# The bias of the expert matmuls from two copies of its table, two banks at a time

## Chip, core and metric

One core of one Trainium2 chip runs the whole kernel. The metric is the device time of one execution in microseconds (us). PE is the matrix engine (TensorE), PEld its weight loads, DVE the vector engine, ACT the scalar engine, POOL is GpSimd, SP is the engine whose queue issues most transfers.

## What is computed

A block of three token mixers (differential attention, a chunkwise matrix memory, cross-attention) adds its result to the stream `h` of 512 tokens by 1024 values. Behind it stands a feed-forward layer of 32 experts, of which each token uses 4. The part that matters here, cut down:

```python
def moe_ffn(xn, router_w, router_b, w_gate_up, b_gate_up, w_down, b_down):
    logits = (xt @ router_w) + router_b
    top_v, top_i = lax.top_k(logits, TOP_K)              # 4 of 32 experts
    top_w = jax.nn.softmax(top_v, axis=-1)
    ...                                                   # tokens sorted by expert
    h = lax.ragged_dot(xs, w_gate_up, group_sizes) + b_gate_up[e_sorted]
    gate, up = h[:, :D_FF], h[:, D_FF:]
    gate = jnp.minimum(gate, SWIGLU_LIMIT)
    up = jnp.clip(up, -SWIGLU_LIMIT, SWIGLU_LIMIT)
    a = (up + 1.0) * (gate * jax.nn.sigmoid(SWIGLU_ALPHA * gate))
    y = lax.ragged_dot(a, w_down, group_sizes) + b_down[e_sorted]
    ...                                                   # times top_w, summed per token
```

All inputs are float32. `D_FF` is 1024, so `b_gate_up` has 2048 values for each of 32 experts.

## The kernel before

The stages run one after the other: `stage_prep`, `stage_da` (attention), `stage_ca`, `stage_ml`, `stage_mix` (it ends with the output projection, the norm and the router), and `stage_moe`, the experts, from about 1090 us to the end. A product of two float32 matrices is made of three matmuls of the rounded type `R32`: each operand is split into a rounded part (`hi`, made by ACT) and the rest (`lo`, made by DVE), and `unit` (L2133 to L2142) issues hi x hi, hi x lo and lo x hi for each of four blocks of 128 rows.

In `stage_moe` each expert handles 128 gathered tokens. Its weights come as twelve units of 1 MB (positions 0 to 11): eight for the first product, four (`DOWN`, 4 to 7) for the second. SP loads a unit into `moe_raw` as soon as PE has used the one that stood there (`s_use`), ACT rounds it into one of six `moe_hi` buffers, DVE subtracts into `moe_lo`, PE multiplies. The first product fills four banks `Hb[0]` to `Hb[3]` of 512 columns, one call of `up(pe, n, par, j, places)` for each: it waits, issues one matmul that puts the bias row into the bank (L2160), and then two units, 24 matmuls of 128 rows by 512 columns. The second product is `down`; `turn_x` transposes the gathered tokens (8 transposes, L2150), `turn_a` half of the activations (4 transposes, L2191).

The order on PE for one expert is written out by hand in `turn` (L2331 on): `up` for bank 0, `turn_a` for the last half of the expert before, `up` for bank 1, `down` of the expert before, `turn_a` for the first half of this one, `up` for bank 2, `turn_x` for the next expert, `up` for bank 3. So bank 0 follows ordinary matmuls, banks 1, 2 and 3 follow transposes.

The bias matmul takes as moving operand `K.moe_bias`, a table of 128 rows and 2048 columns: rows 0 to 31 the rounded biases of the 32 experts, rows 32 to 63 what the rounding left over, rows 64 to 127 zeros. Its stationary operand `sel[par]` (128 x 128, made by POOL in `bias_row` from a column of `moe_pick`) holds ones in the rows n and 32 + n of expert n and zeros elsewhere, so that each token's row gets that expert's bias.

The table is built in `stage_mix`: SP loads `b_gu` twice into `braw` (L1644 to L1648, the first two of fifteen loads of constants that count on `s_c`; four loads of expert weights follow them in the queue), DVE adds 1 to the `up` part (L1933), ACT rounds the 64 rows into `moe_bias` (L1833), DVE subtracts for rows 32 to 63 (L1951) behind its four additions `add(0, t)` (L1939), and POOL clears rows 64 to 127 (L1871) before its wait for the constants and its cast of the selector (L1875).

The attention stage multiplies the two 64-row halves of each head's queries and keys in plain float32 (L391), the first from rows 0 to 63 and the second from rows 64 to 127, into two banks:

```python
for c in range(2):
    nc.tensor.matmul(Sb[i % 2][c][:, 0:n], qT[par][c * DH:(c + 1) * DH, i * P:(i + 1) * P],
                     kT[par][c * DH:(c + 1) * DH, 0:n], start=True, stop=True).then_inc(s_S, 1)
```

Of the kernel before, what the change touches and what calls it, by code (L numbers as in the profile page):

```python
# [1536 lines left out]
def stage_mix(K, ctx):  # L1537
# [40 lines left out]
    def unit(q, off):  # L1578
# [5 lines left out]
    rt = lambda name, at, n, dt=F32, parts=P: K.place("rt_" + name, n, r0 + 4 * at, dt, parts)  # L1584
    hnT = [rt(f"hnT{i}", i * D, D) for i in range(2)]
    G = [rt(f"spots{h}", at, 8 * P)[:].rearrange("p (k t r) -> p k t r", k=TOPK, t=2) for h, at in enumerate((4096, 0))]
    braw = rt("braw", 2048, 2 * FF, parts=64)
    R = rt("told", 2048, 16 * 3 * NE)[:].rearrange("p (k t f e) -> p k t f e", k=TOPK, t=TT, f=3)
    oh = rt("oh", 3584, 16 * NE)[:].rearrange("p (k t e) -> p k t e", k=TOPK, t=TT)
    gf, combT, bdn = rt("gf", 4096, D), rt("combT", 4096, S, parts=NE), rt("bdn", 5120, D, parts=NE)  # L1590
# [14 lines left out]
         "out_units", "out_units_hi", "out_units_lo", "const", "sumsq", "rstd", "hn", "hn_stored", "hnT", "hnT_kept",  # L1605
         "logits", "chosen", "places", "shifted", "exp", "told", "spots", "listed", "first", "blocks", "offsets",
         "shares", "sharesT", "bias_up", "bias_hi", "moe_hi", "moe_lo"))
    CONSTS = 15 * 16
    b_k = lambda a, n=2: a.unsqueeze(1).broadcast_to([P, TOPK, n, NE])
    b_t = lambda a, n=2: a.unsqueeze(1).broadcast_to([P, n, NE])  # L1610
    b_e = lambda a: a.unsqueeze(2).broadcast_to([P, 2, NE])
# [5 lines left out]
    with nc.Block(no_gpsimd_drain=True) as block:  # L1617
        @block.sync
        def _(sp):


            def pairs(q):
                for i in range(RING):
                    sp.wait_ge(s_y if i % 2 else s_g, q * 2 + (i // 2 - 1))
                    refill(K, sp, q + Q0, i)
            with sp.Fori(1, CA0 // RING + 1) as q:
                pairs(q)

            sp.wait_ge(s_y, KT)
            sp.dma_start(h1, A["x"].rearrange("(t p) d -> p t d", p=P)).then_inc(s_x, 16)  # L1630
            with sp.Fori(CA0 // RING + 1, ML0 // RING + 1) as q:
                pairs(q)
            sp.wait_ge(s_y, 2 * KT)
            sp.dma_start(wx.rearrange("p (u n) -> p u n", u=4),
                         A["w_units"][4 * Q0 + OUT0 + 4:4 * Q0 + OUT0 + 8].rearrange("u p n -> p u n")).then_inc(s_wx, 16)
            with sp.Fori(0, 2) as it:
                for u in range(12):
                    s = it * 4 + u // 3
                    if u % 3 == 1:
                        sp.wait_ge(s_half, s + 1)  # L1640
                    else:
                        sp.wait_ge(s_y if u % 3 else s_g, s + (2 * KT + 1))
                    refill(K, sp, *unit(it * 3 + (ML0 // RING + 1 + Q0), u))
            for dst, name in ((braw[0:NE, :], "b_gu"), (braw[NE:2 * NE, :], "b_gu"), (gf[:], "g_ffn"), (rw[:], "rw"),  # L1644
                              (rbias[:], "rb"), (rev[:], "rev"), (eb[:], "eb"), (tri[:], "tri"), (iota[:], "iota"),
                              (tokf[:], "tokf"), (lim[:], "lim"), (bdn[:], "b_dn"), (K.rec[:], "rec"),
                              (K.orec[:], "orec"), (K.moe_pick[:], "pick")):
                sp.dma_start(dst, A[name]).then_inc(s_c, 16)  # L1648
            for u in range(4):
                sp.dma_start(K.moe_raw[u][:], A["w_moe"][u]).then_inc(K.s_moew[u], 16)  # L1650
            sp.dma_start(K.lists.rearrange("(p r) f -> p (r f)", p=P), A["fill"]).then_inc(K.s_fill, 16)
            sp.dma_start(K.over, A["ove"]).then_inc(K.s_fill, 16)
            for t in range(TT):
                sp.wait_ge(s_hn, t + 1)
                sp.dma_start(K.hn_d[t * P:(t + 1) * P, :], hn[:, t, :]).then_inc(s_hd, 16)
            for u in (8, 9, 10, 11, 4, 5, 6, 7):
                sp.wait_ge(s_o, 2 * TT)
                sp.dma_start(K.moe_raw[u][:], A["w_moe"][u]).then_inc(K.s_moew[u], 16)
# [131 lines left out]
        @block.scalar  # L1790
        def _(act):
            chain = Chain(act, K.chains["act"])

            def sigmoid(s, par, col):
                act.wait_ge(s_sg, START - 1 + s)
                chain(nc.scalar.activation(bg[par][:], K.col("b_gate", 0, 24)[:, ds(col, 1)], ACT.Copy))
                act.wait_ge(s_g, s + 1)
                act.wait_ge(s_m, START - 1 + s)
                nc.scalar.activation(sg[par][:], gb[par][:], ACT.Sigmoid, bias=bg[par][:]).then_inc(s_sg, 1)

            act.wait_ge(K.s_yda, 16)
            for k in range(KT):
                tile_hi(YDA, k)
            for kind, nxt, first in ((0, YCA, 0), (1, YML, KT // 2)):
                if kind:
                    act.wait_ge(s_y, KT)
                with act.Fori(first, first + KT // 2) as it:
                    for i in range(2):
                        unit_hi(K, act, *unit(it + Q0, 2 * i + 2))
                        unit_hi(K, act, *unit(it + Q0, 2 * i + 3))  # L1810
                        tile_hi(nxt, it * 2 + (i - 2 * first))
                        sigmoid(it * 2 + i, i, it * 2 + i)
                    chain.restart()
            act.wait_ge(s_y, 2 * KT)
            for k in range(KT, 2 * KT):
                tile_hi(YML, k)
            with act.Fori(0, 2) as it:
                for i in range(4):
                    for n in range(3):
                        unit_hi(K, act, *unit(it * 3 + (ML0 // RING + Q0), 3 * i + 2 + n))  # L1820
                    sigmoid(it * 4 + (2 * KT + i), i % 2, it * 4 + (2 * KT + i))
                    act.wait_ge(s_add, START + KT + it * 4 + (i + 1))
                    tile_hi(MIX, it * 4 + i)
                chain.restart()
            for g in range(2, 4):
                unit_hi(K, act, *unit(OUT0 // RING + Q0, g))
            act.wait_ge(s_y, 3 * KT)
            act.wait_ge(s_wx, 16)
            for u in range(4):
                w = slice(u * 1024, (u + 1) * 1024)  # L1830
                nc.scalar.activation(wxh[:, w], wx[:, w], ACT.Copy).then_inc(s_xhi, 1)
            act.wait_ge(s_b1, 1)
            nc.scalar.activation(K.moe_bias[0:64, :], braw[:], ACT.Copy).then_inc(s_bh, 1)  # L1833

            def keep_hnT(t):
                act.wait_ge(s_tr, t + 1)
                if t >= 2:
                    act.wait_ge(s_lg, t - 1)
                for i in range(2):
                    op = nc.scalar.activation(hnT[t % 2][:, i * 512:(i + 1) * 512], K.banks[4 + t % 2 * 2 + i][:], ACT.Copy)  # L1840
                op.then_inc(s_trk, 1)

            def moe_hi(u):
                act.wait_ge(K.s_moew[u], 16)
                act.wait_ge(s_o, TT)
                nc.scalar.activation(K.moe_hi[u][:], K.moe_raw[u][:], ACT.Copy).then_inc(s_mhi, 1)

            for t in range(TT):
                act.wait_ge(s_h, TT + t + 1)
                nc.scalar.activation(hn[:, t, :], h1[:, t, :], ACT.Square, accum_out=ss[:, t:t + 1]).then_inc(s_ss, 1)  # L1850
                if t:
                    keep_hnT(t - 1)
                if t < 3:
                    moe_hi(t)
            keep_hnT(3)
            for h in range(2):
                act.wait_ge(s_ex, h + 1)
                nc.scalar.activation(ex[:, :, H[h]], ex[:, :, H[h]], ACT.Exp).then_inc(s_exd, 1)
                if h == 0:
                    moe_hi(3)  # L1860
            act.wait_ge(s_cbT, 1)
            nc.scalar.activation(combT[:], K.banks[4][0:NE, :], ACT.Copy)

        @block.gpsimd
        def _(pool):
# [2 lines left out]
            chain = Chain(pool, K.chains["pool"])  # L1868
            pool.wait_ge(s_m, START + 3 * KT)
            pool.wait_ge(s_add, START + 2 * KT)  # L1870
            chain(nc.gpsimd.memset(K.moe_bias[64:P, :].bitcast(F32), 0.0))  # L1871
            chain(nc.gpsimd.memset(K.moe_Xg[:], 0.0))
            pool.wait_ge(s_c, CONSTS)
            for e in range(2):
# [18 lines left out]
        def _(dve):  # L1893
# [54 lines left out]
            for t in range(TT):  # L1948
                add(0, t)
            dve.wait_ge(s_bh, 1)  # L1950
            nc.vector.tensor_tensor(K.moe_bias[NE:2 * NE, :], braw[NE:2 * NE, :], K.moe_bias[NE:2 * NE, :].bitcast(F32),  # L1951
                                    ALU.subtract)

            def normed(t):
                dve.wait_ge(s_rs, t + 1)
# [99 lines left out]
def stage_moe(K, ctx):  # L2055
# [97 lines left out]
    def up(pe, n, par, j, places):  # L2153

        if j == 0:
            pe.wait_ge(s_XTl, n + 1)
            pe.wait_ge(s_sel, n + 1)
        if j % 2 == 0 and not (isinstance(n, int) and n == 0):
            pe.wait_ge(s_a, n * 2 + (j // 2 - 1))
        nc.tensor.matmul(Hb[j][:], sel[par][:], K.moe_bias[:, j * HF:(j + 1) * HF], start=True, stop=False)  # L2160
        for half in range(2):
            done, pos, ring = places[half]
            unit(pe, done, pos, ring, Hb[j], XTh[par], XTl[par], 4 * half, False, half == 1)
# [475 lines left out]
def layouts(x, mem, attn_norm_g, w_in, b_gate, da_q_norm_g, da_k_norm_g, da_lambda_q1, da_lambda_k1,  # L2639
# [85 lines left out]
    out["b_gu"] = np.asarray(b_gate_up)[0].reshape(NE, 2, 2, HF).transpose(0, 2, 1, 3).reshape(NE, 2 * FF)  # L2725
    out["b_dn"] = np.asarray(b_down)[0]
    pick = np.zeros((P, NE), np.float32)
    pick[np.arange(2 * NE), np.arange(2 * NE) % NE] = 1.0
    out["pick"] = pick
    fill = np.zeros((LROWS, 4), np.int32)  # L2730
    fill[:, 0] = FAR
# [16 lines left out]
```

## Time and profile before

| | us |
|---|---|
| median of 3 runs (2265.37 to 2269.64) | 2266.33 |
| profiled execution | 2267.04 |
| its span, first to last instruction | 2265.2 |
| PE busy in the span | 2200.0 |
| DVE busy | 1577.4 |
| ACT busy | 1303.7 |
| POOL busy | 301.6 |

The span is the stretch from the first to the last instruction of the profiled execution. A timeline row has the start and the length of a piece in us; with xN several records of one kind are merged, and the length goes from the start of the first to the end of the last. Matmuls overlap each other, since their ends include the way through the array: what counts is the step from one start to the next.

### The profile page before, as it was taken

What the parts mean: (1) busy time and instruction counts of PE and PEld (TensorE: products, weight loads), DVE (VectorE), ACT (ScalarE), POOL (GpSimd) and SP (SyncE); (2) the same over time, 40 slices, a digit from 0 to 9 for tenths busy, and PEclk for the clock granted to TensorE, in tenths of its full rate; (3) what the DMA queues carried; (4) which work ended last, traced back from release to release, by engine and by line L of the source; (5) the groups of instructions that cost most, each with busy time, mean ns of one, the idle gap of its engine ahead of it and who ended that gap; (6) DMA issues with size and microseconds to landing.
All of it is one profiled execution on the core that took longest, in us unless ns stands there. A gap on an engine that the chain in (4) does not pass through costs nothing.

```text
span 2265.2 us, 30275 instructions
## 1 busy us (share of the span) xinstructions
PE 2200.0 (97%) x10198; PEld 1783.0 (79%) x10198; DVE 1577.4 (70%) x1697; ACT 1303.7 (58%) x1528; POOL 301.6 (13%) x398
## 2 busy tenths in 40 slices
PE   6999899999999999998899999999999999999998
PEld 6888676776767888887678888888888888888886
DVE  5777454754344334345598988889888898988886
ACT  5556443443223333233287777777777777777774
POOL 3333100202220000000111010110101111011110
PEclk8999999999999999998699999999999999999999
DMA  4110332321113334344599999999999999999993
GB/s 184 57 56 28 103 112 76 137 62 32 47 47 103 100 132 132 101 124 185 217 351 365 376 365 366 365 365 359 371 364 366 360 368 369 368 369 370 366 364 127
DMA packets 89011, 515.71 MB, mean 228 GB/s; under 512 B 15108, under 2 KB 16132, under 8 KB 38184
## 3 DMA queue, kind: packets, MB, share of 16 engines
q1 hardware_dynamic: 79448, 498.05, 59.2%
q0 software_dynamic: 9216, 16.81, 3.1%
q8 instruction: 35, 0.57, 0.1%
q14 instruction: 24, 0.20, 0.0%
q10 hardware_dynamic: 288, 0.09, 0.0%
HBM read 508.59 MB, written 23.33 MB: 235 GB/s over the span
## 4 chain that ended last, share of the span: by engine, by line
PE 67%; DVE 1%; issue 0%; DMA 0%; ACT 0%; POOL 0%; POOLq 0%; DVEq 0%; ACTq 0%
PE bank L2139 15%; PE bank L2141 15%; PE bank L2140 15%; PE bank L1671 5%; PE bank L1672 5%; PE bank L1673 5%; PE bank L2160 1%; PE bank L2150 1%; PE bank L2191 1%; PE bank L1708 1%; PE bank L1710 1%; PE bank L1709 1%; PE bank L2175 1%; DVE moe_lo L2130 0%; PE bank L1735 0%
## 5 line engine op out<-in xcount | busy, mean ns | idle before, releaser
L2130 DVE TENSOR_TENSOR moe_lo<-moe_raw,moe_hi 128x2048 fp32r<-128x2048 f32 x382 | 855.0, 2284 | 11.3 <-ACT moe_hi L2123 10.3
L2123 ACT ACTIVATE moe_hi<-moe_raw 128x2048 fp32r<-128x2048 f32 x380 | 728.7, 1920 | 166.4 <-PE bank L2141 160.4
L2139 PE MATMUL bank<-moe_hi,moe_XTh 128*128 128x512 f32 x1024 | 404.3, 395 | 0.0
L2140 PE MATMUL bank<-moe_lo,moe_XTh 128*128 128x512 f32 x1024 | 404.1, 395 | 0.0
L2141 PE MATMUL bank<-moe_hi,moe_XTl 128*128 128x512 f32 x1024 | 403.7, 394 | 0.0
L168 ACT ACTIVATE unit_hi<-unit_raw 128x1024 fp32r<-128x1024 f32 x116 | 122.2, 1059 | 236.0 <-DMA unit_raw<-in_w_units 229.4
L174 DVE TENSOR_TENSOR unit_lo<-unit_raw,unit_hi 128x1024 fp32r<-128x1024 f32 x116 | 146.1, 1265 | 160.7 <-ACT unit_hi L168 160.2
L2141 PEld LDWEIGHTS bank<-moe_hi,moe_XTl 128*128 128x128 f32 x1024 | 193.5, 189 | 44.6
L2140 PEld LDWEIGHTS bank<-moe_lo,moe_XTh 128*128 128x128 f32 x1024 | 193.4, 189 | 44.4
L2139 PEld LDWEIGHTS bank<-moe_hi,moe_XTh 128*128 128x128 f32 x1024 | 193.9, 189 | 40.3
L2139 PE MATMUL bank<-moe_hi,moe_aTh 128*128 128x512 f32 x512 | 199.5, 390 | 0.5 <-DVE moe_lo L2130 0.5
L2141 PE MATMUL bank<-moe_hi,moe_aTl 128*128 128x512 f32 x512 | 199.5, 390 | 0.0
L2140 PE MATMUL bank<-moe_lo,moe_aTh 128*128 128x512 f32 x512 | 199.2, 389 | 0.0
L2289 POOL DMA_INDIRECT out<-moe_y,moe_LS x32 | 51.6, 1611 | 735.4 <-ACT moe_y L2261 735.4
L2139 PEld LDWEIGHTS bank<-moe_hi,moe_aTh 128*128 128x128 f32 x512 | 96.2, 188 | 20.8 <-DVE moe_lo L2130 0.7
L2141 PEld LDWEIGHTS bank<-moe_hi,moe_aTl 128*128 128x128 f32 x512 | 96.1, 188 | 20.2
L2140 PEld LDWEIGHTS bank<-moe_lo,moe_aTh 128*128 128x128 f32 x512 | 96.1, 188 | 20.0
L1671 PE MATMUL bank<-yH,unit_hi 128*128 128x512 f32 x256 | 100.0, 391 | 0.0
L1673 PE MATMUL bank<-yH,unit_lo 128*128 128x512 f32 x256 | 99.7, 389 | 0.0
L1126 PE MATMUL bank<-xnH,unit_hi 128*128 128x512 f32 x232 | 95.8, 413 | 3.4 <-ACT ml_xm L1289 3.4
L352 PE MATMUL bank<-da_slab_hi,xnH 128*128 128x384 f32 x256 | 91.7, 358 | 5.5 <-DVE da_slab_lo L631 5.5
L1127 PE MATMUL bank<-xnH,unit_lo 128*128 128x512 f32 x232 | 91.8, 396 | 0.0
(364 smaller groups left out, 3646.2 us busy)
## 6 DMA issues: line engine op xcount, KB each, us to landing
moe_raw<-in_w_moe SPq DMA_DIRECT2D x384, 1024.0 KB, 7.0
unit_raw<-in_w_units SPq DMA_DIRECT2D x116, 512.0 KB, 3.5
da_slab<-in_w_qkv SPq DMA_DIRECT2D x8, 1536.0 KB, 6.9
x_sb<-in_x SPq DMA_DIRECT2D x4, 512.0 KB, 5.4
yda_d<-y_daT SPq DMA_DIRECT2D x1, 2048.0 KB, 6.3
y_daT<-in_blocks_qk SPq DMA_DIRECT2D x1, 2048.0 KB, 10.2
y_daT<-yda_d SPq DMA_DIRECT2D x1, 2048.0 KB, 8.0
y_daT<-in_x SPq DMA_DIRECT2D x1, 2048.0 KB, 8.7
```

Source lines behind the costliest of these rows:

```text
L168: K.nc.scalar.activation(K.whi[:, i, :], K.wraw[:, i, :], ACT.Copy).then_inc(K.s_whi, 1)
L174: K.nc.vector.tensor_tensor(K.wlo[:, i, :], K.wraw[:, i, :], K.whi[:, i, :].bitcast(F32), ALU.subtract).then_inc(K.s_wlo, 1)
L1126: nc.tensor.matmul(out, K.whi[:, i, w], K.xnH[:, k, :], start=(k == 0), stop=False)
L1127: nc.tensor.matmul(out, K.wlo[:, i, w], K.xnH[:, k, :], start=False, stop=False)
L1671: nc.tensor.matmul(bank[:], whi[:, i, w], hi[:, x], start=(k0 + k == 0), stop=False)
L1672: nc.tensor.matmul(bank[:], whi[:, i, w], xl, start=False, stop=False)
L1673: mm = nc.tensor.matmul(bank[:], wl, hi[:, x], start=False, stop=(k0 + k == depth - 1))
L2123: nc.scalar.activation(HI[ring(n, pos)][:], RAW[pos][:], ACT.Copy).then_inc(s_hi, 1)
L2130: nc.vector.tensor_tensor(LO[pos][:], RAW[pos][:], HI[ring(n, pos)][:].bitcast(F32), ALU.subtract).then_inc(s_lo, 1)
L2139: nc.tensor.matmul(bank[:], xh[:, x], HI[ring][:, w], start=start and k == 0, stop=False)
L2140: nc.tensor.matmul(bank[:], xh[:, x], LO[pos][:, w], start=False, stop=False)
L2141: mm = nc.tensor.matmul(bank[:], xl[:, x], HI[ring][:, w], start=False, stop=stop and k == 3)
```

## The change

The table of biases is written twice, in rows 0 to 63 and again in rows 64 to 127. SP loads `b_gu` four times instead of two, ACT rounds 128 rows instead of 64, DVE subtracts for rows 32 to 63 and for rows 96 to 127, POOL's clearing of the lower half goes, and `moe_pick` gets ones for all four groups of 32 rows. In `up`, the even banks now issue two bias matmuls in a row: rows 0 to 63 for bank j and rows 64 to 127 for bank j + 1. The odd banks issue none. The count of bias matmuls stays at four per expert.

```diff
@@ stage_mix
-    braw = rt("braw", 2048, 2 * FF, parts=64)
+    braw = rt("braw", 2048, 2 * FF)
-    CONSTS = 15 * 16
+    CONSTS = 17 * 16
-            for dst, name in ((braw[0:NE, :], "b_gu"), (braw[NE:2 * NE, :], "b_gu"), (gf[:], "g_ffn"), (rw[:], "rw"),
+            for i in range(P // NE):
+                sp.dma_start(braw[i * NE:(i + 1) * NE, :], A["b_gu"]).then_inc(s_c, 16)
+            for dst, name in ((gf[:], "g_ffn"), (rw[:], "rw"),
-            nc.scalar.activation(K.moe_bias[0:64, :], braw[:], ACT.Copy).then_inc(s_bh, 1)
+            nc.scalar.activation(K.moe_bias[:], braw[:], ACT.Copy).then_inc(s_bh, 1)
-            chain(nc.gpsimd.memset(K.moe_bias[64:P, :].bitcast(F32), 0.0))
-            nc.vector.tensor_tensor(K.moe_bias[NE:2 * NE, :], braw[NE:2 * NE, :], K.moe_bias[NE:2 * NE, :].bitcast(F32),
-                                    ALU.subtract)
+            for rows in (slice(NE, 2 * NE), slice(3 * NE, 4 * NE)):
+                nc.vector.tensor_tensor(K.moe_bias[rows, :], braw[rows, :], K.moe_bias[rows, :].bitcast(F32), ALU.subtract)
@@ stage_moe, up
-        nc.tensor.matmul(Hb[j][:], sel[par][:], K.moe_bias[:, j * HF:(j + 1) * HF], start=True, stop=False)
+        if j % 2 == 0:
+            for i in range(2):
+                rows, cols = slice(64 * i, 64 * i + 64), slice((j + i) * HF, (j + i + 1) * HF)
+                nc.tensor.matmul(Hb[j + i][:], sel[par][rows, :], K.moe_bias[rows, cols], start=True, stop=False)
@@ layouts
-    pick[np.arange(2 * NE), np.arange(2 * NE) % NE] = 1.0
+    pick[np.arange(P), np.arange(P) % NE] = 1.0
```

On PE, at the head of an expert (bank 0), before. The tile `bank` is a bank of PSUM; REGISTER_ALU and ISA rows are the bookkeeping of waits.

```order
L2140 MATMUL bank<-moe_lo_5748,moe_XTh_8240 128x512
L2141 MATMUL bank<-moe_hi_5754,moe_XTl_8242 128x512
L2156 REGISTER_ALU
L2159 REGISTER_ALU
L2160 MATMUL bank<-moe_bias,moe_sel 128x512
L2135 ISA
L2139 MATMUL bank<-moe_hi_5749,moe_XTh_8239 128x512
L2140 MATMUL bank<-moe_lo_5737,moe_XTh_8239 128x512
```

And after:

```order
L2141 MATMUL bank<-moe_lo_5748,moe_XTh_8241 128x512
L2142 MATMUL bank<-moe_hi_5754,moe_XTl_8243 128x512
L2157 REGISTER_ALU
L2160 REGISTER_ALU
L2164 MATMUL bank<-moe_bias,moe_sel 128x512 x2
L2136 ISA
L2140 MATMUL bank<-moe_hi_5749,moe_XTh_8240 128x512
L2141 MATMUL bank<-moe_lo_5737,moe_XTh_8240 128x512
```

Ahead of bank 0 stand two bias matmuls now, the second for bank 1. On PE before bank 1 of the same expert, before:

```order
L2141 MATMUL bank<-moe_hi_5750,moe_XTl_8241 128x512
L2187 REGISTER_ALU
L2191 MATMUL bank<-ident,moe_a 128x128 x4
L2160 MATMUL bank<-moe_bias,moe_sel 128x512
L2135 REGISTER_ALU
L2139 MATMUL bank<-moe_hi_5751,moe_XTh_8239 128x512
```

And after:

```order
L2142 MATMUL bank<-moe_hi_5750,moe_XTl_8242 128x512
L2191 REGISTER_ALU
L2195 MATMUL bank<-ident,moe_a 128x128 x4
L2136 REGISTER_ALU
L2140 MATMUL bank<-moe_hi_5751,moe_XTh_8240 128x512
L2141 MATMUL bank<-moe_lo_5737,moe_XTh_8240 128x512
```

Behind the transposes the units of bank 1 follow at once. On PE before bank 2, before:

```order
L2141 MATMUL bank<-moe_hi_5750,moe_aTl 128x512
L2187 REGISTER_ALU
L2191 MATMUL bank<-ident,moe_a 128x128 x4
L2160 MATMUL bank<-moe_bias,moe_sel 128x512
L2135 REGISTER_ALU
L2139 MATMUL bank<-moe_hi_5751,moe_XTh_8239 128x512
```

And after:

```order
L2142 MATMUL bank<-moe_hi_5750,moe_aTl 128x512
L2191 REGISTER_ALU
L2195 MATMUL bank<-ident,moe_a 128x128 x4
L2164 MATMUL bank<-moe_bias,moe_sel 128x512 x2
L2136 REGISTER_ALU
L2140 MATMUL bank<-moe_hi_5751,moe_XTh_8240 128x512
```

Here the pair stands behind four transposes, and bank 3, behind eight, has none.

## Rows read from the trace of the kernel before

**Rows 1.** The page: busy time by engine, DMA share in 40 slices.

```profile
PE 2200.0 (97%) x10198; PEld 1783.0 (79%) x10198; DVE 1577.4 (70%) x1697; ACT 1303.7 (58%) x1528; POOL 301.6 (13%) x398
...
DMA  4110332321113334344599999999999999999993
```

**Rows 2.** By stretch: us; busy PE, PEld, DVE, ACT, POOL; clock, DMA share, GB/s.

```profile
1200.00:2200.00 1000.00, 1000.00 (x4589) 822.93 (x4588) 888.10 (x561) 761.48 (x560) 113.03 (x140) 1.00 0.98 366
```

**Rows 3.** Waits in 1200 to 2200: who for whom, us, times, longest us.

```profile
ACT moe_hi L2123 <- PE bank L2141: 130.3, 182, 1.1
...
SPq L2106 <- PE bank L2141: 797.5, 335, 3.3
```

**Rows 4.** One line's instructions: the bias matmuls, L2160.

```profile
L2160 PE MATMUL bank<-moe_bias,moe_sel x128: 396/476/797, 1095.3 to 2238.8; 128*128 128x512 f32 x128
```

**Rows 5.** Timeline of PE: start us, us, what; a bias behind ordinary matmuls.

```profile
1494.21 0.40 PE L2141 MATMUL bank<-moe_hi,moe_XTl 128*128 128x512 f32 x1
1494.44 0.40 PE L2160 MATMUL bank<-moe_bias,moe_sel 128*128 128x512 f32 x1
1494.68 0.39 PE L2139 MATMUL bank<-moe_hi,moe_XTh 128*128 128x512 f32 x1
```

**Rows 6.** Timeline of PE: a bias behind four transposes.

```profile
1500.29 0.60 PE L2191 MATMUL bank<-ident,moe_a 128*128 128x128 f32 x4
1500.64 0.48 PE L2160 MATMUL bank<-moe_bias,moe_sel 128*128 128x512 f32 x1
1500.96 0.39 PE L2139 MATMUL bank<-moe_hi,moe_XTh 128*128 128x512 f32 x1
```

**Rows 7.** Timeline of PE: a float32 pair of 64 rows among ordinary matmuls.

```profile
242.71 1.13 PE L391 MATMUL bank<-da_kT,da_qT 64*128 64x512 f32 x4
243.77 0.50 PE L366 MATMUL bank<-unit_hi,memH 128*128 128x512 f32 x1
244.10 0.40 PE L367 MATMUL bank<-unit_lo,memH 128*128 128x512 f32 x1
```

**Rows 8.** Timeline of PE in short windows: passes of pairs, 384 and 512 columns.

```profile
57.12 0.92 PE L391 MATMUL bank<-da_kT,da_qT 64*128 64x384 f32 x4
57.97 0.44 PE L352 MATMUL bank<-da_slab_hi,xnH 128*128 128x384 f32 x1
...
165.14 0.27 PE L414 MATMUL bank<-ident,da_a 128*128 128x128 f32 x1
165.34 0.70 PE L391 MATMUL bank<-da_kT,da_qT 64*128 64x512 f32 x2
...
165.87 0.60 PE L391 MATMUL bank<-da_kT,da_qT 64*128 64x512 f32 x2
```

**Rows 9.** Timeline of PE: two steps from 128 rows to fewer.

```profile
515.69 0.39 PE L1128 MATMUL bank<-xnL,unit_hi 128*128 128x512 f32 x1
516.01 0.69 PE L1199 MATMUL bank<-y_daT,ml_sel 4*128 4x512 f32 x1
...
1102.71 0.39 PE L2141 MATMUL bank<-moe_hi,moe_XTl 128*128 128x512 f32 x1
1103.03 0.69 PE L2175 MATMUL bank<-rt_bdn,rt_combT 32*128 32x512 f32 x1
```

**Rows 10.** Timelines of SP's queue, DVE and ACT where the table is built.

```profile
1008.37 0.80 SPq L1648 DMA_DIRECT2D rt_braw<-in_b_gu  x2
...
1019.17 0.85 DVE L1933 TENSOR_SCALAR rt_braw<-rt_braw 64x512 f32<-64x512 f32 x2 [0.29 <-DMA moe_pick<-in_pick]
...
1025.44 0.69 DVE L1939 TENSOR_TENSOR y_daT<-bank,y_daT 128x512 f32<-128x512 f32 x1 [5.28 <-PE bank L1710]
...
1030.17 2.28 DVE L1951 TENSOR_TENSOR moe_bias<-rt_braw,moe_bias 32x2048 fp32r<-32x2048 f32 x1
1034.89 0.69 DVE L1939 TENSOR_TENSOR y_daT<-bank,y_daT 128x512 f32<-128x512 f32 x1 [2.44 <-PE bank L1710]
...
1035.61 1.06 ACT L1850 ACTIVATE rt_hn<-y_daT 128x1024 f32<-128x1024 f32 x1 [13.65 <-DVE y_daT L1939]
```

## The prediction

> **What bounds the kernel now.** I read four views in this order. First the page [rows 1]: PE is busy 97% of the span, and in the second half the DMA engines are nearly full there too, so the page alone leaves open which of the two sets the pace of the expert stage. The view by stretches [rows 2] repeats it for 1200 to 2200 us: PE 1000.00 of 1000.00 us, clock 1.00, DMA share 0.98, DVE 888, ACT 761. The view of waits decides it [rows 3]: in that stretch ACT waits for PE to free a buffer (130.3 us over 182 waits) and the queue that issues the weight loads waits for PE in the same way (797.5 us over 335 waits), while the answer for PE has no row at all. The transfers are issued as PE frees their buffers; they run close to their limit, but it is PE that paces them. So what PE loses here goes to the end of the kernel in full, while a faster PE would soon meet the 0.98.
>
> The bias is 128 matmuls, 4 for each of 32 experts [rows 4]. The timeline gives the price of one. In a row of ordinary matmuls of 128 rows by 512 columns the start-to-start step is 0.23 us, and the bias takes one step like any other: 1494.21 to 1494.44 to 1494.68 [rows 5]. Behind four transposes the bias starts about 0.03 us after the last one (the group of 0.60 us starts at 1500.29, a transpose lasts 0.27 [rows 8], so the last starts near 1500.62) and the next matmul 0.32 us after it [rows 6]; the 0.09 above 0.23 is a weight load that nothing covers, because the transposes are too short. Without the bias the next matmul would stand in its place and pay that instead, so there too one bias is worth one step of 0.233 us. Four per expert are 0.93 us, 29.8 us in all.
>
> **What the change adds and takes.** An expert now has two pairs in place of four single matmuls. A pair are two matmuls of 64 rows each, one with rows 0 to 63 and one with rows 64 to 127, into two banks. Two single biases (before banks 1 and 3, both behind transposes) vanish: 2 x 0.233 = 0.467 us saved per expert. The two that are left (before bank 0, behind an ordinary matmul, and before bank 2, behind transposes) become pairs, and a pair costs what it takes to go from 128-row work to 64-row work and back. The attention stage of this same kernel has such pairs, at L391: the two halves of a head, rows 0 to 63 and 64 to 127, in plain float32, which leaves two records for each matmul, and ordinary 128x512 matmuls on both sides in its last heads.
>
> First, do the halves run together? Of the four records of a 512-column pair, two lie within 0.70 us from 165.34 and two within 0.60 us from 165.87 [rows 8], where one lasts 0.69 and 0.59; so they start 0.01 us apart, in twos. The four take 1.06 us up to the next matmul [rows 7], and with 384 columns 0.85 us. The 0.21 us between them, over two passes of 128 columns, is 0.83 ns per column and pass for both halves. They do run together. What is left of 1.06 us when 2 x 0.425 us of streaming are taken off is 0.20 us, which does not grow with the columns: 0.10 us before the first pass starts to stream (the first records last 0.10 us longer than the second) and 0.09 us between the last column and the next 128-row matmul.
>
> Second, the way in. Twice a rounded 128x512 matmul is followed by one of fewer rows with nothing between them, and the step is 0.32 us both times [rows 9], against 0.233. Behind a transpose it is 0.20 us, 165.14 to 165.34 [rows 8]; from one transpose to the next it is 0.11 (four in 0.60 us, the last of them 0.27).
>
> Third, the way out. The first 128-row matmul behind a pair is followed by the next one after 0.33 us, 243.77 to 244.10 [rows 7]: again 0.10 us for a weight load in the open.
>
> The pair of the change is of the rounded type, whose 128-row matmuls stream 512 columns in at most their step of 0.23 us; I take 0.213, half the 0.425 of the float32 pass. From its start to the next matmul: 0.10 + 0.213 + 0.01 + 0.09 = 0.41 us. Before bank 0, from the last ordinary matmul to the second one behind the pair: 0.32 + 0.41 + 0.335 = 1.065 us, where three steps stand now, 0.70 us: +0.365. Before bank 2: 0.20 + 0.41 + 0.335 = 0.945 us, where 0.03 + 0.32 + 0.233 = 0.583 stand now: +0.362. Per expert 0.365 + 0.362 - 0.467 = +0.26 us; times 32 that is **+8.3 us**. In other words, a pair costs 0.60 us, the two single matmuls that it replaces 0.467. Rows 4 has biases of up to 797 ns beside the median of 476: a few matmuls of the first expert run slower and start from an idle PE, so this one expert may come out a few tenths of a us apart; I leave it in the product.
>
> The Trainium skill, in "TensorEngine Tiling (Array Packing)", Key Properties, says that a change of tiling mode drains TensorE; rows 7 and 9 agree, with 0.09 us on either side beside the 0.10 us of open weight load, and it is this rule that speaks against the change.
>
> **The stage before the experts.** Two more loads of 256 KB stand first in SP's queue, ahead of the other constants and of four loads of expert weights: two issues of 0.40 us [rows 10], and 0.5 MB. DVE waits for the last constant at 1019.17 and would start some 1 to 2 us later (0.8 us of issues and the bytes), but its next instruction at 1025.44 has 5.28 us of waiting for PE in front of it; ACT, which rounds the table behind it, waits 13.65 us before its next instruction at 1035.61. The rounding goes over 128 rows instead of 64 with the same 2048 columns in each row, which I take to cost the same; were it twice as long, ACT's 13.65 us would still cover it. POOL casts the selector behind the same wait, and its next use is behind ACT's instruction at 1035.61. DVE gets a second subtraction of 2.28 us at 1032.45 and had 2.44 us idle there until PE's next bank: it fits with 0.1 to 0.2 us left. POOL loses its memset, which stood ahead of its wait for the constants. All this I take as 0. If the cover of the subtraction were gone it would cost up to 2.3 us.
>
> **Sum.** Profiled execution 2267.04 us (span 2265.2) + 8.3 = 2275.3. The median shown is 0.7 us lower than that execution: 2266.33 + 8.3 = **2274.7 us**.
>
> **Rivals.**
> 1. *Packing is free, faster.* The switch drains nothing for this type, or the weight loads on both sides are pulled ahead. Then a pair costs one step, 64 steps of 0.233 us go, -14.9 us: 2251.4. The point from which it decides is plain: the switches of a pair, 0.38 us by the rows, must fall under 0.247 us for the change to gain. Against it stands that the way in is read behind the very same type (rows 9); for it, that the way out is read only behind float32 pairs. 0.06. The Trainium skill, "TensorE: Matmul & The Clock Gate", Measured speedup vs the span model, gives a pack the duration of one matmul plus about 4 ns for each further tile, and by that rule the change would come out at this rival's time; the start distance agrees with the rows (0.01 us), the ends do not.
> 2. *Half of the switch is hidden.* The way out after a short rounded pair costs nothing, -0.19 us per pair: 64 x (0.13 - 0.19) = -3.8 us, 2262.5; with only one of its two parts hidden, +2 us, 2268.5. 0.07 for both together, most of it within 0.2%.
> 3. *The change does not do what it says.* The two halves of the rounded type stream one after the other: 64 x 0.213 = 13.6 us more, 2288.3. Rows 8 speak against it, though for float32. 0.06.
> 4. *PE is not the bound.* Then the DMA share of 0.98 absorbs the 8 us and nothing changes. The waits of rows 3 speak against it. 0.02.
> The forecast itself has 0.79.
>
> **How the numbers follow.** Slower by over 0.2%, which is about what a measurement of this kernel can tell from no change (4.5 us): forecast and rival 3, 0.85. Within 0.2%: rival 4 and most of rival 2, 0.07. Faster: rival 1 and a rest of rival 2, 0.08. The range round the forecast: each of the four pieces of a switch is read to 0.01 or 0.02 us, 64 x 0.04 = 2.6 us either way; downward also a part of the way out, to **2270**; upward the subtraction on DVE (2.3 us) and streams of two halves that hinder each other by 0.05 us, 3.2 us more, to **2282**. That leaves rivals 1 to 3 outside, about 2 in 10.
>
> **What the profile after should show.** L2164 with 128 matmuls of 64 rows in twos, 0.01 us apart. From a pair's start to the next matmul 0.41 us (0.23 if rival 1 is right, 0.62 if rival 3 is), the step into bank 0's pair 0.32, the step from the first matmul behind a pair to the second 0.33. Banks 1 and 3 start without a bias. PE busy without waits and a clock of 1.00 from 1200 to 2200 us, ACT's waits for PE a little longer. The first expert matmul of 512 columns within 1 us of where it stands now; if it is later, the stage before has slipped. The prediction is wrong if the expert stage alone grows by less than 5 or more than 15 us.

## The result and the profile after

The changed kernel takes 2277.4 us (median of 5 runs, 2276.09 to 2281.2), the kernel before 2266.33 us. The ratio is 1.0051, with an interval of 1.0041 to 1.0062: slower by 11.1 us, where 8.3 were forecast. The profiled execution after took 2281.2 us, the longest of its five, with a span of 2279.2 us.

The page, with the lines that answer to [rows 1]:

```profile
span 2279.2 us, 30277 instructions
...
PE 2213.2 (97%) x10198; PEld 1769.9 (78%) x10198; DVE 1577.6 (69%) x1698; ACT 1300.8 (57%) x1528; POOL 305.7 (13%) x397
```

PE has the same 10198 matmul records and is busy 13.2 us longer. The weight loads are busy 13.1 us less, 12 of them because the two loads of a pair run at the same time (64 x 0.19 us), and no other engine has grown by more than 5 us. By stretch, 1200 to 2200 us as in [rows 2] (us; busy PE, PEld, DVE, ACT, POOL; clock; DMA share; GB/s), and the waits as in [rows 3]:

```profile
1200.00:2200.00 1000.00, 1000.00 (x4546) 802.83 (x4545) 876.70 (x555) 751.14 (x556) 120.18 (x140) 1.00 0.98 363
```

```profile
ACT moe_hi L2124 <- PE bank L2142: 142.8, 180, 1.5
...
SPq L2107 <- PE bank L2142: 801.3, 332, 3.3
```

In the same 1000 us PE does 4546 matmuls instead of 4589, its clock is still 1.00, and ACT waits for it 142.8 us instead of 130.3. The loads move 363 GB/s instead of 366, at the same share of 0.98. PE waits for nothing that the view of its waits shows, and sets the pace before and after.

The length of the expert stage can be read without what stands ahead of it from the transposes of the activations, whose first and last start mark the same two places in every kernel. One line's instructions, L2191 before and L2195 after:

```profile
L2191 PE MATMUL bank<-ident,moe_a x256: 270/272/331, 1129.2 to 2247.8; 128*128 128x128 f32 x128
```

```profile
L2195 PE MATMUL bank<-ident,moe_a x256: 270/272/327, 1133.2 to 2261.9; 128*128 128x128 f32 x128
```

That is 1118.6 us before and 1128.7 after: 10.1 us more over the 31 experts in between, 0.33 us per expert. The other 4 us between the two spans stand ahead of the first mark: 3.2 us of them ahead of the first bias matmul (1095.3 before, 1098.5 after) and 0.8 inside the first expert. The attention scores (L391), ahead of which the two kernels are the same, start at 51.8 us before and at 53.9 in this execution: 2.1 of the 3.2 us. `table_only` and `one_session`, below, have all that the change puts ahead of the experts, and their first bias matmuls stand at 1093.7 and 1093.9, earlier than in the kernel before. So the 3.2 us are scatter of the execution that the profiler happened to take. Part of the 0.8 can be scatter too: from the first bias matmul to the first mark, the four kernels without a 64-row bias (before, `table_only`, `adjacent_full`, `one_place_full`) take 33.9 to 34.5 us, this one 34.7. The change accounts for 10.1 us and at most 0.8 more, 10.9, beside the 11.1 between the medians.

The timeline of PE at the head of an expert, bank 0, as in [rows 5]:

```profile
1320.94 0.39 PE L2142 MATMUL bank<-moe_hi,moe_XTl 128*128 128x512 f32 x1
1321.26 0.49 PE L2164 MATMUL bank<-moe_bias,moe_sel 64*128 64x512 f32 x2
1321.69 0.50 PE L2140 MATMUL bank<-moe_hi,moe_XTh 128*128 128x512 f32 x1
1322.03 0.39 PE L2141 MATMUL bank<-moe_lo,moe_XTh 128*128 128x512 f32 x1
```

And ahead of bank 2, behind four transposes, as in [rows 6]:

```profile
1344.09 0.60 PE L2195 MATMUL bank<-ident,moe_a 128*128 128x128 f32 x4
1344.62 0.50 PE L2164 MATMUL bank<-moe_bias,moe_sel 64*128 64x512 f32 x2
1345.05 0.50 PE L2140 MATMUL bank<-moe_hi,moe_XTh 128*128 128x512 f32 x1
1345.38 0.39 PE L2141 MATMUL bank<-moe_lo,moe_XTh 128*128 128x512 f32 x1
```

Ahead of bank 1, behind four transposes, where no bias stands now:

```profile
1327.27 0.60 PE L2195 MATMUL bank<-ident,moe_a 128*128 128x128 f32 x4
1327.62 0.48 PE L2140 MATMUL bank<-moe_hi,moe_XTh 128*128 128x512 f32 x1
1327.94 0.40 PE L2141 MATMUL bank<-moe_lo,moe_XTh 128*128 128x512 f32 x1
```

The steps are 0.35 and 0.32 us, as in [rows 6], with the matmul of the unit in the place of the bias: what is gone is one ordinary step.

In a pair, two matmuls fit in 0.49 or 0.50 us, which is the length of one (492 ns in the middle by the view of this line): they start together. But the step into the pair is 0.32 us, from the pair to the next matmul 0.43, and from that to the second 0.34. Three steps, 1.09 us, stand where 0.70 stood before. The weight loads stand differently as well, in the same stretch of the timeline, for PEld:

```profile
1320.71 0.19 PEld L2142 LDWEIGHTS bank<-moe_hi,moe_XTl 128*128 128x128 f32 x1
1321.26 0.19 PEld L2164 LDWEIGHTS bank<-moe_bias,moe_sel 64*128 64x128 f32 x2 [0.36 <-issue]
1321.69 0.19 PEld L2140 LDWEIGHTS bank<-moe_hi,moe_XTh 128*128 128x128 f32 x1 [0.24 <-issue]
1321.80 0.19 PEld L2141 LDWEIGHTS bank<-moe_lo,moe_XTh 128*128 128x128 f32 x1
```

The load for an ordinary matmul starts with the matmul ahead of it. The load for the pair starts with the pair itself, 0.36 us after PEld fell idle, and the load for the matmul behind the pair again starts with that matmul (0.24 us idle). No load crosses this change of rows in either direction. How much of the 0.39 us is this wait for a load, and how much is something else in the engine, no run here separates.

### The profile page after: what moved, and what is told of

The parts are those of the page before. It is cut to its first block, busy times and chain, and to the rows that moved or that the text cites. A ratio compares the mean times of both kernels' runs of the same rounds, so it can differ in the third digit from the quotient of the medians.

```text
span 2279.2 us, 30277 instructions
## 1 busy us (share of the span) xinstructions
PE 2213.2 (97%) x10198; PEld 1769.9 (78%) x10198; DVE 1577.6 (69%) x1698; ACT 1300.8 (57%) x1528; POOL 305.7 (13%) x397
## 4 chain that ended last, share of the span: by engine, by line
PE 67%; DVE 1%; issue 0%; DMA 0%; ACT 0%; POOL 0%; POOLq 0%; DVEq 0%; ACTq 0%
PE bank L2140 16%; PE bank L2142 15%; PE bank L2141 15%; PE bank L1673 5%; PE bank L1674 4%; PE bank L1675 4%; PE bank L2151 1%; PE bank L2195 1%; PE bank L2164 1%; PE bank L1710 1%; PE bank L1712 1%; PE bank L1711 1%; PE bank L2179 0%; DVE moe_lo L2131 0%; PE bank L1737 0%
## 5 line engine op out<-in xcount | busy, mean ns | idle before, releaser
L2140 PE MATMUL bank<-moe_hi,moe_XTh 128*128 128x512 f32 x1024 | 416.9, 407 | 0.0
L2219 DVE TENSOR_TENSOR moe_XTl<-bank,moe_XTh 128x512 fp32r<-128x512 f32 x64 | 41.2, 686 | 72.8 <-ACT moe_XTh L2213 72.8
```

The costliest lines, as they stand in the source:

```text
L2140: nc.tensor.matmul(bank[:], xh[:, x], HI[ring][:, w], start=start and k == 0, stop=False)
```

## The experiments

Theory: halves of the array stream at the same time, and what costs is the change between 128-row and 64-row work, once in and once out for each place where 64-row matmuls stand. The rivals were a loss in the stage that builds the table, a loss by the new order of the bias matmuls, and halves that gain nothing from each other. `adjacent_full`, `same_half`, `four_switches` and `one_place_full` are diffs against the kernel before, `table_only` and `one_session` against the changed one.

### table_only: everything except the matmuls

```diff
-        if j % 2 == 0:
-            for i in range(2):
-                rows, cols = slice(64 * i, 64 * i + 64), slice((j + i) * HF, (j + i + 1) * HF)
-                nc.tensor.matmul(Hb[j + i][:], sel[par][rows, :], K.moe_bias[rows, cols], start=True, stop=False)
+        nc.tensor.matmul(Hb[j][:], sel[par][:], K.moe_bias[:, j * HF:(j + 1) * HF], start=True, stop=False)
...
-    pick[np.arange(P), np.arange(P) % NE] = 1.0
+    pick[np.arange(2 * NE), np.arange(2 * NE) % NE] = 1.0
```

> The whole change except the matmuls: four loads of the bias table, 128 rows rounded, a second subtraction, no memset; but one bias matmul of 128 rows per bank as before (the selector has ones only in its first 64 rows). Theory (the cost is the switch between 128-row and 64-row work on PE): 2266.3 us as before, within 1 us, and 35.76 us per expert. Rival (part of the loss comes from the stage that builds the table: loads, DVE's second subtraction with 0.1 to 0.2 us of slack): up to 2.3 us more, and the first expert matmul later by that.

Measured: 2266.83 us, ratio 1.0002 (0.9993 to 1.0012). The line of the transposes:

```profile
L2192 PE MATMUL bank<-ident,moe_a x256: 270/272/327, 1127.8 to 2246.3; 128*128 128x128 f32 x128
```

1118.5 us, as before. The second subtraction is in the profile, and so is what covers it. The timeline of DVE, as in [rows 10]:

```profile
1020.84 0.85 DVE L1934 TENSOR_SCALAR rt_braw<-rt_braw 128x512 f32<-128x512 f32 x2 [2.89 <-DMA moe_pick<-in_pick]
...
1023.99 0.69 DVE L1940 TENSOR_TENSOR y_daT<-bank,y_daT 128x512 f32<-128x512 f32 x1 [2.16 <-PE bank L1712]
...
1028.72 4.58 DVE L1953 TENSOR_TENSOR moe_bias<-rt_braw,moe_bias 32x2048 fp32r<-32x2048 f32 x2
1033.44 0.69 DVE L1940 TENSOR_TENSOR y_daT<-bank,y_daT 128x512 f32<-128x512 f32 x1
```

The two subtractions take 4.58 us, and the next addition starts 4.72 us after their start, exactly as it did behind one (1030.17 to 1034.89): the slack of 0.1 to 0.2 us was there and was enough. DVE now waits 2.89 us for the last constant, and its wait for PE behind that is down from 5.28 to 2.16 us. The rival of the table stage, up to 2.3 us, falls by the trace: the subtraction is covered and the first bias matmul is not later. The interval of the times alone (up to 2.7 us) would not exclude it.

### adjacent_full: the order alone

```diff
-        nc.tensor.matmul(Hb[j][:], sel[par][:], K.moe_bias[:, j * HF:(j + 1) * HF], start=True, stop=False)
+        if j % 2 == 0:
+            for i in range(2):
+                nc.tensor.matmul(Hb[j + i][:], sel[par][:], K.moe_bias[:, (j + i) * HF:(j + i + 1) * HF], start=True,
+                                 stop=False)
```

> Kernel before, but the bias matmul of the odd bank is issued right behind that of the even bank, both of 128 rows. Theory: order alone costs nothing, 2266.3 us within 1 us, 35.76 us per expert. Rival (the order matters, because a bias written earlier or the missing matmul behind the transposes changes the steps there): 32 x 0.1 us or more, 2269.5 us.

Measured: 2267.76 us, ratio 1.0007 (0.9997 to 1.0016).

```profile
L2194 PE MATMUL bank<-ident,moe_a x256: 270/272/328, 1129.1 to 2248.2; 128*128 128x128 f32 x128
```

1119.1 us: 0.5 us more than before, 0.02 us per expert. The median is 1.5 us above what was expected, where 1 us was allowed, and still cannot be told from nothing. In the trace 0.5 us is a small part of the 10.1; if it is more than the scatter of one trace, it belongs to the order, not to the rows.

### same_half: the same switches, nothing at the same time

```diff
-        nc.tensor.matmul(Hb[j][:], sel[par][:], K.moe_bias[:, j * HF:(j + 1) * HF], start=True, stop=False)
+        if j % 2 == 0:
+            for i in range(2):
+                nc.tensor.matmul(Hb[j + i][:], sel[par][0:64, :], K.moe_bias[0:64, (j + i) * HF:(j + i + 1) * HF],
+                                 start=True, stop=False)
```

> Table and selector of before; at the even banks two matmuls of 64 rows, both from rows 0 to 63, one for each bank. Same switches as the change, no second half to run beside. Theory (halves of the change stream at the same time, and a switch costs the same whatever the second matmul is): the change's time plus 64 x 0.22 us, 2291 us; inside a pair a step of 0.22 to 0.23 us where the change has 0.003. Rival (the halves of the change gain nothing from each other): 2277 us as the change.

Measured: 2290.21 us, ratio 1.0099 (1.0082 to 1.0116). The timeline of PE, bank 0:

```profile
1320.18 0.39 PE L2141 MATMUL bank<-moe_hi,moe_XTl 128*128 128x512 f32 x1
1320.50 0.72 PE L2162 MATMUL bank<-moe_bias,moe_sel 64*128 64x512 f32 x2
1321.15 0.50 PE L2139 MATMUL bank<-moe_hi,moe_XTh 128*128 128x512 f32 x1
1321.49 0.40 PE L2140 MATMUL bank<-moe_lo,moe_XTh 128*128 128x512 f32 x1
```

The steps in (0.32) and behind (0.34) are those of the change. The pair itself takes 0.65 us to the next matmul instead of 0.43: one more stream of 0.22 us. Inside it the expectation missed. A narrower window of the timeline has the second matmul:

```profile
1320.83 0.39 PE L2162 MATMUL bank<-moe_bias,moe_sel 64*128 64x512 f32 x1
```

The step inside the pair is 0.33 us, not 0.22 to 0.23, and from there to the 128-row matmul it is 0.32 instead of 0.43; the sum alone came out as expected. The weight loads of this pair are pulled ahead, since both of them end 0.29 us after the first one starts, before the second matmul; the load behind the pair again starts with its own matmul:

```profile
1320.50 0.29 PEld L2162 LDWEIGHTS bank<-moe_bias,moe_sel 64*128 64x128 f32 x2 [0.36 <-issue]
1321.15 0.19 PEld L2139 LDWEIGHTS bank<-moe_hi,moe_XTh 128*128 128x128 f32 x1 [0.36 <-issue]
```

The line of the transposes:

```profile
L2194 PE MATMUL bank<-ident,moe_a x256: 270/272/327, 1130.5 to 2271.9; 128*128 128x128 f32 x128
```

64 x 0.22 = 14.1 us, against 12.8 us between the two medians and 12.7 between the two stages (1141.4 and 1128.7); the 1.3 us between step and stage are not explained. So the halves of the change do stream at the same time, and rival 3 of the prediction falls for the rounded type too.

### four_switches: a single 64-row matmul at each bank

```diff
-        nc.tensor.matmul(Hb[j][:], sel[par][:], K.moe_bias[:, j * HF:(j + 1) * HF], start=True, stop=False)
+        nc.tensor.matmul(Hb[j][:], sel[par][0:64, :], K.moe_bias[0:64, j * HF:(j + 1) * HF], start=True, stop=False)
```

> Table and selector of before; every bank gets its bias from one matmul of 64 rows (rows 0 to 63) where the 128-row one stood. Four single 64-row matmuls per expert, so four switches there and back. Theory: each costs what a pair of the change costs, 0.62 us by the trace of after, where 0.233 stands in the kernel before: 128 x 0.39 = 49.5 us more, 2316 us. Rival (a 64-row matmul is cheap by itself, the loss sits in having two of them for different halves): 2266 to 2270 us.

Measured: 2314.27 us, ratio 1.0206 (1.0189 to 1.0223), 48.2 us over the kernel before in the same runs.

```profile
1325.09 0.39 PE L2141 MATMUL bank<-moe_hi,moe_XTl 128*128 128x512 f32 x1
1325.41 0.49 PE L2160 MATMUL bank<-moe_bias,moe_sel 64*128 64x512 f32 x1
1325.83 0.50 PE L2139 MATMUL bank<-moe_hi,moe_XTh 128*128 128x512 f32 x1
1326.17 0.39 PE L2140 MATMUL bank<-moe_lo,moe_XTh 128*128 128x512 f32 x1
```

```profile
L2191 PE MATMUL bank<-ident,moe_a x256: 270/272/330, 1131.2 to 2297.9; 128*128 128x128 f32 x128
```

These are the steps of the change with one matmul where it has two: 0.32, 0.42, 0.34. A single 64-row matmul costs as much as a pair, to 0.01 us. The stage is 1166.7 us long, 48.1 more than before. 48.2 us over 128 places is 0.38 us for each switch there and back, which is what the float32 pairs of the attention stage had given. This run alone separates the price of the switch from everything else in the change, and two such switches per expert less two saved matmuls are the loss of the change: 64 x (0.61 - 0.467) = 9.2 us of it, the halves' stream and the order being most of the rest.

### one_session: both pairs in one place

```diff
-    def up(pe, n, par, j, places):
+    def up(pe, n, par, j, places, own=False, nxt=False):
...
-        if j % 2 == 0:
+        pairs = ([(par, 0)] if own and j == 0 else []) + ([(par, 2)] if j == 2 else []) + ([(1 - par, 0)] if nxt else [])
+        if nxt:
+            pe.wait_ge(s_sel, n + 2)
+            pe.wait_ge(s_a, n * 2 + 1)
+        for p, b in pairs:
             for i in range(2):
-                rows, cols = slice(64 * i, 64 * i + 64), slice((j + i) * HF, (j + i + 1) * HF)
-                nc.tensor.matmul(Hb[j + i][:], sel[par][rows, :], K.moe_bias[rows, cols], start=True, stop=False)
+                rows, cols = slice(64 * i, 64 * i + 64), slice((b + i) * HF, (b + i + 1) * HF)
+                nc.tensor.matmul(Hb[b + i][:], sel[p][rows, :], K.moe_bias[rows, cols], start=True, stop=False)
...
-                up(pe, n, par, 2, places(n, 8))
+                up(pe, n, par, 2, places(n, 8), nxt=more)
```

(The first expert takes its own pair ahead of bank 0 and that of the second expert ahead of its bank 3.)

> Built on the changed kernel. All four bias matmuls that an expert's turn needs are issued in one place, ahead of bank 2: the pair for banks 2 and 3 of this expert and, right behind it, the pair for banks 0 and 1 of the next one (their banks are free by then, PE has already waited for that). One switch there and back per expert instead of two. Theory (a switch costs 0.38 to 0.40 us and a pair's stream 0.22): one place costs 0.62 + 0.23 = 0.85 us per expert, where the kernel before has 0.93 and the change 1.24. So 32 x 0.08 = 2.7 us less than before, 2263.5 us, about 35.67 us per expert; it would beat both by little. Rival (each pair costs 0.62 us by itself, wherever it stands): 2277 us as the change.

Measured: 2265.29 us, ratio to the kernel before 0.9998 (0.9989 to 1.0007). The timeline of PE ahead of bank 2, and the line of the transposes:

```profile
1337.58 0.73 PE L2168 MATMUL bank<-moe_bias,moe_sel 64*128 64x512 f32 x4
1338.24 0.50 PE L2140 MATMUL bank<-moe_hi,moe_XTh 128*128 128x512 f32 x1
1338.58 0.39 PE L2141 MATMUL bank<-moe_lo,moe_XTh 128*128 128x512 f32 x1
```

```profile
L2199 PE MATMUL bank<-ident,moe_a x256: 270/272/333, 1128.1 to 2244.8; 128*128 128x128 f32 x128
```

Four matmuls take 0.66 us to the next one, where a pair takes 0.43: the second pair costs 0.23 us, the price of a single 128-row matmul, once the switch is paid. The stage is 1116.7 us long, 12.0 less than in the change and 1.9 less than before. The rival (2277 us) falls, and the price of a switch is paid once for two pairs, as the theory has it. The gain over the kernel before was put too high: 2.7 us were expected, the stage of this one trace gives 1.9 and the medians 0.9, which does not clear the scatter of the times.

### one_place_full: the control for it

```diff
-    def up(pe, n, par, j, places):
+    def up(pe, n, par, j, places, own=False, nxt=False):
...
-        nc.tensor.matmul(Hb[j][:], sel[par][:], K.moe_bias[:, j * HF:(j + 1) * HF], start=True, stop=False)
+        pairs = ([(par, 0)] if own and j == 0 else []) + ([(par, 2)] if j == 2 else []) + ([(1 - par, 0)] if nxt else [])
+        if nxt:
+            pe.wait_ge(s_sel, n + 2)
+            pe.wait_ge(s_a, n * 2 + 1)
+        for p, b in pairs:
+            for i in range(2):
+                nc.tensor.matmul(Hb[b + i][:], sel[p][:], K.moe_bias[:, (b + i) * HF:(b + i + 1) * HF], start=True,
+                                 stop=False)
...
```

(The calls of `up` are changed as in `one_session`.)

> Control for the one before: the same order (four bias matmuls in one place ahead of bank 2, two of them for the next expert), but on the kernel before, with its table and matmuls of 128 rows. Theory: four steps of 0.233 us wherever they stand, 2266.3 us within 1 us, 35.76 us per expert. Rival (the new place itself gains, by the missing matmuls behind the other transposes): 2263 us or less, and then the gain of the other kernel is not one of switches.

Measured: 2267.28 us, ratio 1.0003 (0.9993 to 1.0012).

```profile
L2198 PE MATMUL bank<-ident,moe_a x256: 270/272/327, 1131.0 to 2249.0; 128*128 128x128 f32 x128
```

1118.0 us, 0.6 less than before. A matmul of 128 rows costs its step wherever it stands, to within 0.02 us per expert. Of the 1.9 us that `one_session` gains in the stage, the new place can account for 0.6.

The stage lengths side by side:

| kernel | expert stage, us | against before | per expert, over 31 | switches per expert |
|---|---|---|---|---|
| before | 1118.6 | | | 0 |
| table_only | 1118.5 | -0.1 | 0.00 | 0 |
| adjacent_full | 1119.1 | +0.5 | +0.02 | 0 |
| one_place_full | 1118.0 | -0.6 | -0.02 | 0 |
| one_session | 1116.7 | -1.9 | -0.06 | 1 |
| changed kernel | 1128.7 | +10.1 | +0.33 | 2 |
| same_half | 1141.4 | +22.8 | +0.74 | 2 |
| four_switches | 1166.7 | +48.1 | +1.55 | 4 |

## Why the prediction came out as it did

**The bound.** PE paces the expert stage; right, by the waits of the profile after, and because 0.33 us more per expert arrives at the end in full.

**Two single biases gone.** 0.467 us per expert was forecast: right by the steps, since behind the transposes of bank 1 those before and after differ by the bias's own step alone. The stage of `adjacent_full` is longer than that of before by 0.02 us per expert all the same. The prediction took the order to cost nothing; whether these 0.02 us are the order or the scatter of one trace stays open.

**The halves at the same time.** Right: 64-row matmuls of the rounded type start together as those in float32 did, and `same_half` puts 0.22 us on each pair when they cannot.

**The way in.** 0.32 us behind an ordinary matmul: right, 1320.94 to 1321.26. 0.20 behind transposes: right; the four of 1344.09 take 0.60, the last of them starts 0.27 before their end, at 1344.42, the pair at 1344.62.

**From the pair to the next matmul.** This is the term that was too small: 0.41 us forecast, 0.43 measured in both places. The sum took 0.213 us for the stream, half of a float32 pass; in the rounded type a further 64-row matmul from the same rows adds 0.22 (`same_half`) and a further pair 0.23 (`one_session`), about what a further ordinary matmul adds. Twice 0.02 us per expert.

**The way out.** 0.335 us forecast, 0.34 and 0.33 measured. That it was read behind float32 pairs made no difference, so the rivals that hide part of a switch (1 and 2) fall.

**The sum.** 0.26 us per expert forecast, 0.33 measured. Averaged over the trace, the steps at the two places of pairs add 0.39 us each, where 0.365 and 0.362 were forecast: 0.05 of the gap, 0.04 of it the term from the pair to the next matmul and the rest the last digit of the steps. The other 0.02 lie outside the pairs, as in `adjacent_full`. With 32 experts the forecast was 8.3 us and the trace gives at most 10.9 with the first expert's 0.8; the medians differ by 11.1, and their interval of 0.41% to 0.62% is 9.3 to 14.1 us. The mechanism was right and its size a quarter too low.

**The table stage.** Taken as 0, and no loss is seen (`table_only`). ACT rounds 128 rows in the same 1.92 us as 64, as assumed. One estimate in it was low: DVE's start behind the constants was put 1 to 2 us later. Its wait for the last constant grew from 0.29 to 2.89 us in `table_only`, and its cover shrank by 3.1 us (5.28 to 2.16). It was enough.

**A sign that pointed the wrong way.** The prediction wanted the first expert matmul within 1 us of its old place, and took a later one for a slip of the stage before. It stands 3.2 us later in the profile after (1095.3 to 1098.5), and the table stage is not the cause, since `table_only` and `one_session` have it at 1093.7 and 1093.9. That one place, in one execution each, moves by more than the sign allowed for.

**Two rules beside the runs.** The rule of the Trainium skill that speaks against the change ("TensorEngine Tiling (Array Packing)", Key Properties: a change of tiling mode drains the engine) agrees with this kernel in that the change costs time, 0.38 us there and back (`four_switches`, 48.2 us over 128 places); that it is a drain, and not the wait for weight loads, no run shows by itself. The other rule of the Trainium skill ("TensorE: Matmul & The Clock Gate", Measured speedup vs the span model: one matmul's length plus about 4 ns for each further tile) agrees on the length of a pack: two halves within the length of one in the changed kernel. Rival 1 took that length for the whole price, and here the ways in and out come on top of it.

## What to carry to other kernels

Packing two half-height matmuls side by side saves one step of the stream (0.22 us for 512 columns here) and costs a switch there and back (0.38 us here) in each place where full-height work stands around it. One pair alone loses and two pairs in a row are about even (longer rows were not tried); so gather the packed work in one place before asking what packing saves. The price can be read beforehand in any stage of the same kernel that already has half-height matmuls: from start to start, including the first full-height matmul behind them, because part of the switch is paid there (0.34 us instead of 0.23 here).

## What was not expected

A single 64-row matmul among 128-row ones costs 0.61 us where one of 128 rows costs 0.23 (0.233 + 48.2 / 128): using fewer rows is not free even when nothing is packed. Clearing the unused half of a table and multiplying all 128 rows, as the kernel before does, is the cheaper way in this kernel.

A second subtraction of 2.28 us went into a gap of 2.44 us on DVE and left the start of the next instruction where it was, to 0.01 us.
